# A second set of recurrence buffers for odd prefix tiles, scans in place, v decayed as it is evicted, and the prefix state kept in one PSUM bank

## The chip, the cores and the metric

The kernel runs on the 8 cores of one Trainium2 chip, one program on all. Each core has the engines TensorE (PE in the profile), VectorE (DVE), ScalarE (ACT), GpSimd (POOL) and SyncE (SP), and 16 DMA engines. The metric is the device time of the slowest core in microseconds (us).

## The reference, cut to what matters

One decoder block on x of 4 x 4096 tokens by 1024 channels, float32:

```
h  = RMSNorm(x)
[xa, ga, q, k, v, gr, sa, sb] = h @ W_in
yA = gelu(ga) * RG_LRU(causal_conv4(xa))           # gated linear recurrence over the sequence, 512 channels
yB = silu(gr) * HeadRMSNorm(Retention(rope(q), rope(k), v))   # 8 heads of 64, chunks of 128
m  = sigmoid(sa) * (yA @ W_A) + sigmoid(sb) * (yB @ W_B)
x  = x + m @ W_out
x  = x + relu(RMSNorm(x) @ W1)^2 @ W2
out = RMSNorm(x)

RG_LRU:  r, i = sigmoid(xa @ Wr + br), sigmoid(xa @ Wi + bi)      # block-diagonal, 8 blocks of 64
         a = exp(-8 r softplus(-lam));  u = sqrt(1 - a^2) * i * xa;  h_t = a_t h_(t-1) + u_t
Retention, per chunk: out = (q k^T * decay) v + q_decay q S;  S = chunk_decay S + (k k_decay)^T v
```

Both branches carry a state along the sequence: the recurrence its last h (one value per channel), retention a 64x64 matrix S per head.

## The kernel before, in words

**Split.** Each of the 4 sequences belongs to two cores, one for each half of 2048 tokens. A core first runs a *prefix* over the 2048 tokens ahead of its half (tiles 0 to 3, each of 512 tokens), only to get the two states, and then its own half (tiles 4 to 7, called main). Cores with the first half run the same prefix on zeros, and a flag of 0 or 1 multiplies the recurrence state at the end.

**A prefix tile** (functions named `prefix`, L1597 on POOL and its likes on ACT and DVE) computes, with `st` the tile and `j` or `t` one of four blocks: the projections xa (L578), k and v (L587) on PE; the convolution on ACT (L792, L800) and DVE (L1188, L1198); its bf16 cast on POOL (`conv_bf16`, L1492); the two gate matmuls (L598, L600) and their tanh on ACT (`gates`, L825 into the buffers L2, L835 into L3); `gated` on DVE (L1204); then, in the next tile's time, `decays` and `factor` on ACT (L847, L849, L857), `gated_in` on POOL (L1501), `scan` on DVE (L1215) and `carry` on POOL (L1505), which copies the last column of each scan to `hstate`. k is rotated on DVE straight from PSUM (`rope`, L1234 to L1237), v is copied out by ACT (`value`, L808) and multiplied by its decay on POOL (`decayed_v`, L1534). `kv_prefix` (L610, L611) then sums k^T v in a PSUM bank, and `state_add` on DVE (L1247, L1257) masks it and adds it to `st32`. Meanwhile the norm of the next tile is formed: squares on ACT (L766), ones-matmuls on PE (L569), and `apply_h` on DVE (L1169), eight of them, the last of which frees the tile's x buffer.

**Tile 4 starts with `first_main`**: xa, k, q and v and the gates, then the transposes `tq` (L620, L622), the projection ga (L578, weight block 1), scores, the projection gr (L587, weight block 5), and then four chunks of retention (`okv`, first matmul L646) among the sa and sb projections (L578). Each `okv` waits for the state of the one before, which passes through DVE, ACT and POOL.

**Order.** Every engine has its instructions in an order that is written out by hand (`pe_walk`, `prefix`, `first_main`, `merge`, `ffn`), and waits on semaphores. PSUM banks go round in the order of that list.

**Transfers.** Weights lie in HBM as 30 blocks of float32 (`wblk`). Three go to the on-chip ring `wring` at the start. 19 more are turned into bf16 copies in HBM (`scr`) by DMAs that POOL issues (`cast`, L1704): three in each prefix tile, three and then two in `first_main`, two in the first `merge`. They are on DMA queue q0. In a prefix tile POOL first waits for the x of tile `st + 2`, then issues the casts, and only then goes on to `conv_bf16(st, 1)`. SP issues on queue q1, in order: x of the tiles (L500, L501), rotary tables (L508), three stores `scr<-wring` (L531), and the loads `wring<-scr` (L538) of blocks for main: each waits until its slot of the ring is free and its cast has landed. Of these the first is block 1 (ga; its slot is free when xa of tile 4 is done), the second block 5 (gr; free when k of tile 4 is done), the third block 6 (sa).

**In `first_main`** POOL issues three casts after `rope("k", 4, 0)`, and the last two after `rope("q", 4, 3)`.

## Time and profile before

| | us |
|---|---|
| median of 2 runs | 1189.36 (1189.07 to 1189.64) |
| the profiled execution, its own time | 1187.97 |
| its span, slowest core (core 2) | 1186.4 |
| spans of the 8 cores | 1181.2 to 1186.4 |
| PE busy | 1034.6 (87%) |
| DVE, ACT, POOL busy | 502.6, 499.7, 441.0 |

In the profile's 40 slices, PE is busy for 6 to 8 tenths in the first ten (to about 297 us: start, prefix, first_main) and 8 to 9 tenths after. The share of time in which the 16 DMA engines are busy is 8 and 9 tenths in the same stretch, and 3 to 8 after. Prefix tiles 1, 2 and 3 begin at about 73, 120 and 160 us, tile 4 at 197 us. Times in the views are from the start of the span; the releaser behind an arrow is what ended the idle time before an instruction, inferred from semaphores.

### The profile page before, as it was taken

How to read it: one execution, taken by the hardware profiler on the slowest of the kernel's cores; microseconds unless marked ns; L12 is line 12 of the kernel's file. 1: busy time of each engine (PE TensorE's matmuls, PEld its weight loads, DVE VectorE, ACT ScalarE, POOL GpSimd, SP SyncE). 2: the span in 40 equal slices, each digit the busy share in tenths (PEclk: the TensorE clock that was granted, in tenths of full speed). 3: DMA queues.
4: the chain of work that ended last, by engine and by line, in shares of the span. 5: the costliest groups of instructions: out<-in, count | busy, mean ns of one | idle time of the engine just before them, and what ended most of it. 6: DMA issues, size and time to landing. Idle time of an engine off the chain costs nothing.

```text
span 1186.4 us, 16119 instructions; the slowest of 8 cores (1181.2 to 1186.4 us)
## 1 busy us (share of the span) xinstructions
PE 1034.6 (87%) x5021; PEld 469.7 (40%) x5120; DVE 502.6 (42%) x724; ACT 499.7 (42%) x798; POOL 441.0 (37%) x462
## 2 busy tenths in 40 slices
PE   2676678676999999989999999899999998979995
PEld 0232333233444444434444454344444543434442
DVE  2486779754356522422654233236551432330002
ACT  2484877454444543323455332234553322133201
POOL 1115426662213874202148732020487320306500
PEclk9896999789999999999999999899999999989998
DMA  7989999994473437548434466484345674523871
GB/s 168 246 117 140 187 185 155 122 160 161 129 191 131 150 106 140 133 126 294 149 136 172 86 128 151 122 304 143 143 142 98 116 168 155 199 82 141 146 139 71
DMA packets 23458, 178.95 MB, mean 151 GB/s; under 512 B 2800, under 2 KB 2928, under 8 KB 3952
## 3 DMA queue, kind: packets, MB, share of 16 engines
q0 software_dynamic: 6528, 61.35, 33.0%
q1 hardware_dynamic: 15696, 108.18, 27.7%
q10 hardware_dynamic: 1152, 8.39, 1.7%
q8 instruction: 45, 0.74, 0.3%
q14 instruction: 37, 0.30, 0.1%
HBM read 222.99 MB, written 31.46 MB: 214 GB/s over the span
## 4 chain that ended last, share of the span: by engine, by line
PE 66%; DMA 12%; issue 6%; DVE 5%; POOL 5%; ACT 5%; SPq 0%; DVEq 0%; another core or an unknown queue 0%; ACTq 0%; POOLq 0%
PE psF L708 17%; PE psF L695 15%; PE psP L578 11%; PE psP L587 7%; DMA sb_wring<-wblk 4%; PE psF L686 4%; DMA sb_x<-xt 4%; DMA sb_wring<-scr 3%; PE psX L678 2%; PE psY L678 2%; PE psS L569 2%; DVE sb_h L1169 2%; POOL sb_hid L1501 1%; PE psF L587 1%; DMA sb_R<-cstage 1%
## 5 line engine op out<-in xcount | busy, mean ns | idle before, releaser
L708 PE MATMUL psF<-sb_hid,sb_wring 128*128 128x512 bf16 x998 | 237.2, 386 | 17.1 <-DMA sb_wring<-wblk 15.6
L695 PE MATMUL psF<-sb_h,sb_wring 128*128 128x512 bf16 x999 | 233.3, 381 | 9.7 <-ACT sb_rl L950 4.0
L1575 POOL TENSOR_TENSOR sb_hid<-sb_rl 128x512 bf16<-128x512 f32 x128 | 140.3, 1098 | 205.0 <-ACT sb_rl L950 204.5
L578 PE MATMUL psP<-sb_h,sb_wring 128*128 128x512 bf16 x741 | 178.4, 389 | 25.9 <-DMA sb_wring<-wblk 11.0
L766 ACT ACTIVATE sb_sqb<-sb_x 128x512 bf16<-128x512 f32 x128 | 77.7, 626 | 179.3 <-DVE sb_x L1306 162.0
L695 PEld LDWEIGHTS psF<-sb_h,sb_wring 128*128 128x128 bf16 x1024 | 100.0, 98 | 133.5 <-issue 15.6
L587 PE MATMUL psP<-sb_wring,sb_h 128*128 128x512 bf16 x568 | 142.9, 395 | 9.6 <-DMA sb_wring<-scr 3.7
L708 PEld LDWEIGHTS psF<-sb_hid,sb_wring 128*128 128x128 bf16 x1024 | 98.9, 99 | 132.2 <-issue 25.7
L950 ACT ACTIVATE sb_rl<-psF 128x512 f32<-128x512 f32 x128 | 76.0, 596 | 149.4 <-PE psF L695 126.0
L1306 DVE TENSOR_TENSOR sb_x<-psF,sb_x 128x512 f32<-128x512 f32 x64 | 44.1, 690 | 196.5 <-PE psF L708 161.2
L578 PEld LDWEIGHTS psP<-sb_h,sb_wring 128*128 128x128 bf16 x760 | 75.0, 100 | 117.6 <-issue 35.6
L587 PEld LDWEIGHTS psP<-sb_wring,sb_h 128*128 128x128 bf16 x576 | 57.5, 101 | 81.7 <-issue 21.0
L1169 DVE SCALAR_TENSOR_TENSOR sb_h<-sb_x,sb_ca,sb_rstd 128x512 bf16<-128x512 f32 x96 | 72.9, 812 | 23.7 <-ACT sb_rstd L783 23.7
L569 PE MATMUL psS<-sb_sqb,sb_ones 128*128 128x512 bf16 x127 | 48.5, 405 | 36.2 <-ACT sb_sqb L766 35.6
L1566 POOL TENSOR_TENSOR sb_hid<-sb_hid 128x512 bf16<-128x512 f32 x32 | 40.4, 1267 | 93.2 <-DVE sb_hid L1300 93.1
L1560 POOL TENSOR_TENSOR sb_R<-sb_R,sb_sgr 128x512 bf16<-128x512 f32 x16 | 20.3, 1268 | 140.9 <-DVE sb_R L1291 140.9
L753 ACT ACT_TABLE_LOAD x45 | 57.7, 1283 | 20.4 <-PE psS L569 7.8
L943 ACT ACTIVATE sb_hid<-psP 128x512 f32<-128x512 f32 x53 | 31.3, 597 | 80.1 <-PE psP L578 72.4
L686 PE MATMUL psF<-sb_hid,sb_wring 128*128 128x512 bf16 x250 | 59.8, 379 | 2.6 <-POOL sb_hid L1566 2.3
L1300 DVE SCALAR_TENSOR_TENSOR sb_hid<-sb_hid,psX 128x512 f32<-128x512 f32 x32 | 22.0, 688 | 90.8 <-PE psX L678 82.5
L587 PE MATMUL psF<-sb_wring,sb_h 128*128 128x512 bf16 x189 | 51.4, 419 | 5.9 <-DMA sb_wring<-wblk 5.6
L569 PEld LDWEIGHTS psS<-sb_sqb,sb_ones 128*128 128x128 bf16 x128 | 12.7, 99 | 65.0 <-issue 57.3
(168 smaller groups left out, 1252.4 us busy)
## 6 DMA issues: line engine op xcount, KB each, us to landing
sb_wring<-scr SPq DMA_DIRECT2D x85, 1024.0 KB, 5.1
sb_wring<-wblk POOLq DMA_DIRECT2D x35, 1024.0 KB, 10.3
scr<-wblk POOLq DMA_DIRECT2D x19, 1024.0 KB, 23.5
sb_x<-xt SPq DMA_DIRECT2D x12, 1024.0 KB, 14.6
outT<-sb_x ACTq DMA_DIRECT2D x8, 1024.0 KB, 6.9
scr<-sb_wring SPq DMA_DIRECT2D x3, 1024.0 KB, 25.3
sb_x<-xt POOLq DMA_DIRECT2D x2, 1280.0 KB, 8.9
sb_x<-xt POOLq DMA_DIRECT2D x2, 1024.0 KB, 9.0
```

Of the source, the lines that this page charges most:

```text
L569: pe.matmul(SB_, lhsT=ones, rhs=sqb[:, k % 3, :], start=(c == 0), stop=(c == 7)).then_inc(sems["pe_st"], 1)
L578: ins = pe.matmul(out, lhsT=w3[:, c, cols], rhs=h1(st)[:, c, :], start=(c == 0), stop=(c == 7))
L587: ins = pe.matmul(out, lhsT=h1(st)[:, c, t * 128:(t + 1) * 128], rhs=w3[:, c, :], start=(c == 0), stop=(c == 7))
L678: ins = pe.matmul(out, lhsT=w[:, c, cols], rhs=y[:, c, :], start=(c == 0), stop=(c == 3))
L686: ins = pe.matmul(out, lhsT=w3[:, c, (j % 4) * 128:(j % 4 + 1) * 128], rhs=mT[:, c, :], start=(c == 0), stop=(c == 7))
L695: ins = pe.matmul(out, lhsT=w3[:, c, (u % 4) * 128:(u % 4 + 1) * 128], rhs=H[1][:, c, :], start=(c == 0), stop=(c == 7))
L708: ins = pe.matmul(out, lhsT=w3[:, f, :], rhs=hid[:, f, :], start=(f == 0), stop=(f == 31))
L753: a.preload_act_table_set(names[0])
L766: a.activation(out=sqb[:, k % 3, :], in_=xT[st % 2][:, c, :], func=AF.Square).then_inc(sems["a_sq"], 1)
L950: a.activation(out=rl[u % 2], in_=psum(("f1", st, u)), func=AF.Relu).then_inc(sems["a_rl"], 1)
L1169: v.scalar_tensor_tensor(out=dst[:, c, :], in0=xT[st % 2][:, c, :], scalar=g[:, c:c + 1], in1=rstd[0 if nm == "n2" else 1], op0=ALU.mult, ...
L1575: p.tensor_tensor(out=hid[:, u, :], in0=rl[u % 2], in1=rl[u % 2], op=ALU.mult).then_inc(sems["p_hid"], 1)
```

## The change

**Buffers.** Odd prefix tiles get their own L2 and L3 buffers (`L2o`, `L3o`, in `R` and `gg`), so `gates` of tile st waits for `gated_in` of tile st-2 (`p_um`, n-7) and for the scan of tile st-1 (`d_sc`, n-3), which reads the last column of tile st-2's buffer as its start. `carry` goes from the prefix; the flag is applied in four DVE instructions of one column. **v.** In the prefix `value` (ACT) and `decayed_v` (POOL) go; `value_decayed` on DVE reads v from PSUM and writes it decayed. **State.** `kv_prefix` adds all four tiles into one bank, the transposes' bank T, with start on the very first and stop on the very last matmul; the three `state_add` of the prefix and the one in `first_main` become one `state_start` of one instruction. **Order.** On ACT six squares stand ahead of the roots (`factor`) and not four, on PE the ones-matmuls and the gates are spread differently, on DVE all four `gated` stand behind the last k and v. No DMA is added, removed or changed in its place among its engine's instructions, except for what has left from between them.

```diff
@@ pe_walk, a prefix tile
         do("xa", st, 2)
+        stats("n1", st + 1, 2)
         do("xa", st, 3)
-        stats("n1", st + 1, 2)
+        stats("n1", st + 1, 3)
         do("k", st, 1)
-        stats("n1", st + 1, 3, 4)
+        stats("n1", st + 1, 4, 5)
         do("v", st, 1)
-        stats("n1", st + 1, 5, 6, 7)
+        stats("n1", st + 1, 6)
         do("k", st, 2)
+        stats("n1", st + 1, 7)
         do("gate", st, 0)
+        do("v", st, 2)
         do("gate", st, 1)
-        do("v", st, 2)
+        do("k", st, 3)
         do("gate", st, 2)
-        do("k", st, 3)
+        do("v", st, 3)
         do("gate", st, 3)
-        do("v", st, 3)
...
+    L2o = [R[:, i * T:(i + 1) * T] for i in (1, 2, 3, 4)]
+    L3o = [R[:, i * T:(i + 1) * T] for i in (5, 6)] + gg[0:2]
...
@@ kv_prefix
-                q.wait_ge("p_kdc", 4 * st + 4)
+                q.wait_ge("d_v", 4 * st + 4)
...
-                        pe.matmul(out[:, cols], lhsT=k_r[t][:, cols], rhs=v_t[t][:, cols], start=(t == 0), stop=False)
+                        pe.matmul(KV[:, cols], lhsT=k_r[t][:, cols], rhs=v_t[t][:, cols], start=(st == 0 and j == 0 and t == 0),
+                                  stop=False)
...
@@ gates (ACT)
                 if st <= NST:
-                    if st > 0:
-                        q.wait_ge("p_um", n - 3)
+                    if st == 1:
+
+                        q.wait_ge("p_cst", 4)
+                    elif st > 1:
+                        q.wait_ge("p_um", n - 7)
...
                 if st <= NST:
-                    if st > 0:
-                        q.wait_ge("p_hs", n - 3)
+                    if st > 1:
+
+                        q.wait_ge("d_sc", n - 3)
...
@@ DVE
+                elif st < NST:
+
+                    state = lru3(st - 1, j)[:, T - 1:T]
+                    q.wait_ge("d_sc", n - 3)
+                elif st == NST:
+                    q.wait_ge("d_flag", j + 1)
...
+            def value_decayed(st, t):
+
+                n = 4 * st + t
+                q.wait_ge("pe_v", n + 1)
+                if st > 0:
+                    q.wait_ge("pe_kv", st)
+                v.tensor_tensor(out=heads(v_t[t]), in0=heads(psum(("v", st, t))),
+                                in1=kdecN[:, n, :].unsqueeze(2).broadcast_to([128, 8, 64]),
+                                op=ALU.mult).then_inc(sems["d_v"], 1)
...
+                v.tensor_tensor(out=st32, in0=KV.rearrange("p (j n) -> p j n", j=4),
+                                in1=maskbd.rearrange("p (j n) -> p j n", j=4),
+                                op=ALU.mult).then_inc(sems["d_st"], 1)
...
@@ first_main (DVE)
-                q.wait_ge("p_hs", 4 * NST)
-                v.tensor_scalar(out=hstate, in0=hstate, scalar1=flag, scalar2=None,
-                                op0=ALU.mult).then_inc(sems["d_flag"], 1)
+
+                for j in range(4):
+                    q.wait_ge("d_sc", 4 * (NST - 1) + j + 1)
+                    v.tensor_scalar(out=hstate[:, j:j + 1], in0=lru3(st - 1, j)[:, T - 1:T], scalar1=flag, scalar2=None,
+                                    op0=ALU.mult).then_inc(sems["d_flag"], 1)
...
@@ prefix (POOL)
                 cast(PREFIX_CASTS[st])
                 conv_bf16(st, 1)
-                decayed_v(st, 0)
                 conv_bf16(st, 2)
                 conv_bf16(st, 3)
                 if st > 0:
                     for j in range(4):
                         gated_in(st - 1, j)
-                    for j in range(4):
-                        carry(st - 1, j)
-                decayed_v(st, 1)
-                decayed_v(st, 2)
-                decayed_v(st, 3)
```

How the change moves instructions at the places of which the prediction speaks. First POOL, prefix tile 3 from its three casts on to the casts of `first_main`, before (CAST is `conv_bf16`, L1534 `decayed_v`, L1501 `gated_in`, L1505 `carry`):

```order
L1704 DMA scr<-wblk 32x16384 x3
L1492 CAST sb_hid<-sb_hid 128x512
L1495 COPY sb_xa_ext<-sb_xa_ext 128x3
L1534 TENSOR_TENSOR sb_v_t<-sb_v_t,sb_ca 128x512
...
L1501 TENSOR_TENSOR sb_hid<-sb_hid 128x512 x4
L1505 COPY sb_hstate<-sb_hid 128x1 x4
L1534 TENSOR_TENSOR sb_v_t<-sb_v_t,sb_ca 128x512 x3
L1492 CAST sb_hid<-sb_hid 128x512
L1495 COPY sb_xa_ext<-sb_xa_ext 128x3
L1527 TENSOR_TENSOR sb_k_r<-sb_rt 128x512
L1704 DMA scr<-wblk 32x16384 x3
```

and now:

```order
L1725 DMA scr<-wblk 32x16384 x3
L1529 CAST sb_hid<-sb_hid 128x512
L1532 COPY sb_xa_ext<-sb_xa_ext 128x3
...
L1538 TENSOR_TENSOR sb_hid<-sb_hid 128x512 x4
L1529 CAST sb_hid<-sb_hid 128x512
L1532 COPY sb_xa_ext<-sb_xa_ext 128x3
L1564 TENSOR_TENSOR sb_k_r<-sb_rt 128x512
L1725 DMA scr<-wblk 32x16384 x3
```

The four multiplications of v and the four copies to `hstate` have left; the casts stand where they stood.

Then DVE, from the last `apply_h` (L1169) of prefix tile 3 to the first rotated q of tile 4, before:

```order
L1169 SCALAR_TENSOR_TENSOR sb_h<-sb_x,sb_ca,sb_rstd 128x512 x8
L1204 SCALAR_TENSOR_TENSOR sb_hid<-sb_hid 128x512 x2
L1234 TENSOR_TENSOR sb_k_r<-psF,sb_x 128x512
...
L1204 SCALAR_TENSOR_TENSOR sb_hid<-sb_hid 128x512 x2
L1188 SCALAR_TENSOR_TENSOR sb_hid<-sb_xa_ext,sb_ca,sb_hid 128x512
...
L1247 TENSOR_TENSOR sb_R<-psP,sb_maskbd 128x512
L1257 TENSOR_TENSOR sb_st<-sb_st,sb_R 128x512
L1234 TENSOR_TENSOR sb_sgr<-psF,sb_x 128x512
```

and now (L1270 is `value_decayed`, L1221 `gated`, L1278 `state_start`):

```order
L1186 SCALAR_TENSOR_TENSOR sb_h<-sb_x,sb_ca,sb_rstd 128x512 x8
L1270 TENSOR_TENSOR sb_v_t<-psF,sb_ca 128x512
L1258 TENSOR_TENSOR sb_k_r<-psP,sb_x 128x512
...
L1270 TENSOR_TENSOR sb_v_t<-psF,sb_ca 128x512
L1221 SCALAR_TENSOR_TENSOR sb_R<-sb_R,sb_hid 128x512 x2
L1221 SCALAR_TENSOR_TENSOR sb_gg<-sb_gg,sb_hid 128x512 x2
L1205 SCALAR_TENSOR_TENSOR sb_hid<-sb_xa_ext,sb_ca,sb_hid 128x512
...
L1278 TENSOR_TENSOR sb_st<-psT,sb_maskbd 128x512
L1258 TENSOR_TENSOR sb_sgr<-psF,sb_x 128x512
```

Two evictions of v have come in, two `gated` stand later, and of the two state instructions one is left.

## Rows read from the trace of the kernel before

**Rows 1.** Core 2, busy us by stretch: PE, PEld, DVE, ACT, POOL; clock, DMA, GB/s

```profile
120.00:160.00 40.00, 28.79 (x147) 13.11 (x148) 32.43 (x43) 30.46 (x48) 16.83 (x23) 0.96 0.97 162
...
400.00:500.00 100.00, 97.73 (x552) 46.59 (x561) 35.36 (x55) 41.19 (x68) 55.04 (x55) 1.00 0.55 124
```

**Rows 2.** Waits from 40 to 290 us: total, times, longest

```profile
POOL scr L1704 <- DMA sb_x<-xt: 61.7, 4, 20.2
```

**Rows 3.** Order of time, POOL, core 2: start, us, what, idle before and its releaser

```profile
133.22 1.54 POOL L1704 DMA_DIRECT2D scr<-wblk  x3 [10.88 <-DMA sb_x<-xt]
...
173.74 1.54 POOL L1704 DMA_DIRECT2D scr<-wblk  x3 [11.25 <-DMA sb_x<-xt]
...
175.97 1.05 POOL L1534 TENSOR_TENSOR sb_v_t<-sb_v_t,sb_ca 128x512 bf16<-128x512 bf16 x1
...
204.27 1.54 POOL L1704 DMA_DIRECT2D scr<-wblk  x3
...
241.88 1.05 POOL L1704 DMA_DIRECT2D scr<-wblk  x2
```

**Rows 4.** Order of time, DMAs that SP issues, core 2

```profile
155.96 8.03 SPq L501 DMA_DIRECT2D sb_x<-xt  x1
...
205.17 121.92 SPq L538 DMA_DIRECT2D sb_wring<-scr  x11
```

**Rows 5.** As rows 1, stretches of 5 us

```profile
145.00:150.00 5.00, 3.71 (x17) 1.74 (x18) 5.00 (x9) 3.92 (x8) 3.65 (x5) 1.00 0.98 105
...
240.00:245.00 5.00, 1.17 (x12) 0.64 (x10) 0.53 (x2) 4.97 (x8) 2.96 (x5) 0.90 1.05 274
```

**Rows 6.** Landing of the three casts issued from 204.3 to 205.3, core 2

```profile
DMA to landing us min/median/max: 18.6/26.8/36.2
```

**Rows 7.** Landing of block 1 (ga), issued at 205.17, core 2

```profile
DMA to landing us min/median/max: 39.8/39.8/39.8
```

**Rows 8.** Order of time, PE, core 2, prefix tile 3 and first_main

```profile
175.26 0.59 PE L569 MATMUL psS<-sb_sqb,sb_ones 128*128 128x512 bf16 x1 [4.01 <-ACT sb_sqb L766]
...
224.59 0.59 PE L600 MATMUL psY<-sb_hid,sb_wibd 128*128 128x512 bf16 x1 [7.97 <-ACT sb_hid L835]
...
245.21 3.57 PE L578 MATMUL psP<-sb_h,sb_wring 128*128 128x512 bf16 x8 [4.04 <-DMA sb_wring<-scr]
...
266.96 0.23 PE L646 MATMUL psP<-sb_stbf,sb_R 128*128 128x128 bf16 x1
```

**Rows 9.** Order of time, ACT, core 2, first_main

```profile
223.76 0.69 ACT L835 ACTIVATE sb_hid<-psY,sb_small 128x512 f32<-128x512 f32 x1 [6.56 <-POOL sb_hstate L1505]
```

**Rows 10.** Order of time, DVE, core 2, first_main

```profile
216.35 2.75 DVE L1215 TENSOR_TENSOR_SCAN sb_hid<-sb_L,sb_hstate,sb_hid 128x512 f32<-128x512 f32 x2
...
238.72 0.22 DVE L1349 TENSOR_SCALAR sb_hstate<-sb_hstate,sb_ca 128x4 f32<-128x4 f32 x1
```

**Rows 11.** Order of time, DVE, core 2, end of prefix tile 3

```profile
196.34 0.68 DVE L1234 TENSOR_TENSOR sb_k_r<-psF,sb_x 128x512 bf16<-128x512 f32 x1
```

**Rows 12.** Order of time, PE, core 4, first_main

```profile
256.45 0.38 PE L620 MATMUL psT<-sb_ident,sb_q_r 128*128 128x128 bf16 x4 [3.57 <-DVE sb_R L1273]
256.89 2.99 PE L587 MATMUL psP<-sb_wring,sb_h 128*128 128x512 bf16 x8
...
265.91 0.23 PE L646 MATMUL psP<-sb_stbf,sb_R 128*128 128x128 bf16 x1
```

**Rows 13.** Block 1 (ga) of core 4: span, issue and landing

```profile
core 4 of [0, 1, 2, 3, 4, 5, 6, 7], span 1186.1 us
...
L538 SPq DMA_DIRECT2D sb_wring<-scr x1: 320/320/320, 208.0 to 208.0; - x1
...
DMA to landing us min/median/max: 35.7/35.7/35.7
```

**Rows 14.** Block 5 (gr) of core 4: issue and landing

```profile
L538 SPq DMA_DIRECT2D sb_wring<-scr x1: 319/319/319, 238.9 to 238.9; - x1
...
DMA to landing us min/median/max: 8.0/8.0/8.0
```

More of the change, by code:

```diff
@@ L253, in lru, with lru2, lru3 @@
         return four[j] if st <= NST else two[j % 2]
+    L2o = [R[:, i * T:(i + 1) * T] for i in (1, 2, 3, 4)]
+    L3o = [R[:, i * T:(i + 1) * T] for i in (5, 6)] + gg[0:2]
+    def lru2(st, j):
+        return L2o[j] if st < NST and st % 2 else lru(L2d, L22, st, j)
+    def lru3(st, j):
+        return L3o[j] if st < NST and st % 2 else lru(L3d, L32, st, j)
     kvt = R[:, 0:T].rearrange("p (j n) -> p j n", j=4)
@@ L369, in build_nc @@
             fill("X" if kind == "pa" else "Y", (kind, st, i))
-        elif kind in ("tq", "ty"):
+        elif kind in ("tq", "ty") or kind == "kvp" and st == 0:
             fill("T", (kind, st, i))
@@ L602, in kv_prefix @@
             def kv_prefix(st):
-                q.wait_ge("p_kdc", 4 * st + 4)
+                q.wait_ge("d_v", 4 * st + 4)
                 q.wait_ge("d_rope", rope_no["k", st, 3] + 1)
-                out = two(("kvp", st, 0))
                 for j in range(4):
@@ L609, in kv_prefix @@
                     for t in range(4):
-                        pe.matmul(out[:, cols], lhsT=k_r[t][:, cols], rhs=v_t[t][:, cols], start=(t == 0), stop=False)
-                        ins = pe.matmul(out[:, cols], lhsT=q_r[t][:, cols], rhs=v_t[t][:, cols], start=False,
-                                        stop=(t == 3))
+                        pe.matmul(KV[:, cols], lhsT=k_r[t][:, cols], rhs=v_t[t][:, cols], start=(st == 0 and j == 0 and t == 0),
+                                  stop=False)
+                        ins = pe.matmul(KV[:, cols], lhsT=q_r[t][:, cols], rhs=v_t[t][:, cols], start=False,
+                                        stop=(st == NST - 1 and j == 3 and t == 3))
                 ins.then_inc(sems["pe_kv"], 1)
@@ L1207, in scan @@
             def scan(st, j):
-                n, L3 = 4 * st + j, lru(L3d, L32, st, j)
+                n, L3 = 4 * st + j, lru3(st, j)
                 q.wait_ge("p_um", n + 1)
                 q.wait_ge("a_a", n + 1)
-                if st > 0:
-                    q.wait_ge("p_hs", n - 3)
-                if st == NST:
-                    q.wait_ge("d_flag", 1)
-                v.tensor_tensor_scan(out=L3, data0=lru(L4d, L4b, st, j), data1=L3, initial=hstate[:, j:j + 1],
+                state = hstate[:, j:j + 1]
+                if st == 0:
+                    q.wait_ge("d_zero", 5)
+                elif st < NST:
[3 more added lines that the diff above has]
+                    q.wait_ge("d_flag", j + 1)
+                else:
+                    q.wait_ge("p_hs", n - 3 - 4 * NST)
+                v.tensor_tensor_scan(out=L3, data0=lru(L4d, L4b, st, j), data1=L3, initial=state,
                                      op0=ALU.mult, op1=ALU.add).then_inc(sems["d_sc"], 1)
@@ L1322, in prefix @@
                     apply_h("n1", st + 1, c)
-                gated(st, 0)
-                gated(st, 1)
+                value_decayed(st, 2)
                 rope("k", st, 3)
-                gated(st, 2)
-                gated(st, 3)
+                value_decayed(st, 3)
+                for j in range(4):
+                    gated(st, j)
             def first_main(st):
@@ L1347, in first_main @@
                 rope("k", st, 3)
-                q.wait_ge("p_hs", 4 * NST)
-                v.tensor_scalar(out=hstate, in0=hstate, scalar1=flag, scalar2=None,
-                                op0=ALU.mult).then_inc(sems["d_flag"], 1)
+                for j in range(4):
+                    q.wait_ge("d_sc", 4 * (NST - 1) + j + 1)
+                    v.tensor_scalar(out=hstate[:, j:j + 1], in0=lru3(st - 1, j)[:, T - 1:T], scalar1=flag, scalar2=None,
+                                    op0=ALU.mult).then_inc(sems["d_flag"], 1)
                 rope("q", st, 3)
@@ L1608, in first_main @@
                 gated_in(st - 1, 3)
-                for j in range(4):
-                    carry(st - 1, j)
                 rope("q", st, 1)
```

106 lines of the change are left out of this document (46 added, 60 removed).

## The prediction, made before the changed kernel had run

> **What bounds the kernel now.** I read the busy times by stretch first. From 400 to 500 us PE is busy for 97.7 of 100 us; in a prefix tile it is 28.8 of 40, while the DMA engines show 0.97 [rows 1]. So the time after about 310 us follows PE, the change does not touch it, and only the first 310 us can answer to it. There no compute engine is full either (DVE 32.4, ACT 30.5 of 40), so something is waited for. The table of waits names it: POOL sat for 61.7 us in four waits ahead of its casts, for x of a later tile [rows 2].
>
> The order of time on POOL gives the rhythm. The casts of prefix tile 2 go out at 133.22 and those of tile 3 at 173.74, 40.5 us apart, each as soon as x has landed [rows 3]. While casts run, the engines are at 0.98 and move 105 GB/s [rows 5], and the casts of 204.27 land 8 to 10 us apart, the last after 36.2 us, at 241.5 [rows 6]. The x load that POOL waits for was issued at 155.96, 18 us before it landed at 173.7, and SP stood for 8.03 us in that one issue [rows 4]. Without casts about 274 GB/s go through [rows 5], so 2 MB of x need some 8 us. **A tile's 40 us are therefore three casts of 10 us and an x load of 8 to 10 us, in series**, for a load moves little while casts are queued. The clearest case is block 1 (ga): issued at 205.17, it lands 39.8 us later, at 245.0, 3.5 us after the last of the casts that were queued a microsecond before it [rows 4, 6, 7].
>
> **The change, part by part. Prefix tiles.** The loop that repeats is: x lands, POOL issues casts, casts run, x runs. The compute chain enters it only through the issue of x, which waits for the last `apply_h`. The x of 155.96 had its casts still running for some 9 us (last x landing 173.7 less 8 us of transfer), so compute has 9 us to spare per tile. What the change does inside is all covered by these 9 us and by the idle time of DVE, ACT and POOL:
> - POOL loses four multiplications of v, of which one (1.05 us) stood between the casts and the first scan: the chain to `apply_h` is 1 us shorter [rows 3]. `carry` goes too, which only waited for scans.
> - DVE gains four evictions of v. The nearest row is the first instruction of a k rotation, also one 128x512 read of PSUM times a broadcast, to bf16: 0.68 us [rows 11]. That is 2.7 us per tile, less two instructions of the state at about the same price, 1.4 us: +1.3 us on an engine that is busy for 32.4 of 40 us [rows 1]. Two of the four stand in its wait for `gated_in`, so 1.4 us fall behind `apply_h`.
> - Six squares ahead of the roots take away a wait of PE of 4.0 us per tile [rows 8], and the second buffers take away waits of the gates. PE reaches the next tile's xa sooner and waits for h there.
>
> Sum for the prefix: 0 us, with bounds of -1 (the multiplication, were the loop of compute) and +1.4 (DVE's work behind `apply_h`). If the 9 us of cover were gone, each of these would count three times.
>
> **First_main, the gates.** The tanh into L3 of block 0 started at 223.76, released by POOL's copy of the state [rows 9]; the scan behind that copy is the first of the pair that starts at 216.35 and takes 2.75 us, so it ends at about 217.7 [rows 10]. Now the tanh waits for the scan alone: 223.8 - 217.7 = 6.1 us earlier. Against that, DVE's queue before the scans has two evictions of v more (1.4 us) and one state instruction less (0.7): the scan comes 0.7 us later. PE, which had stood for 7.97 us [rows 8], gets on 5.4 us earlier and, as the rest up to q and v of tile 4 is one stretch of matmuls, stays so. Later DVE flags are four instructions at up to 0.22 us for one [rows 10]: +0.7 us at most, on the last q only.
>
> **What that triggers.** POOL's last two casts stand right behind the last rotated q. They went out at 241.88 [rows 3], just after the casts before them had landed at 241.5; now it is 241.9 - 5.4 = 236.5, while those still run. In the gap the loads had the engines to themselves: 240 to 245 us shows 274 GB/s [rows 5]. On core 4 block 1 was issued at 208.0 and landed at 243.7 [rows 13], block 5 (gr) was issued at 238.9 and landed 8.0 us later, at 246.9 [rows 14]. Now two casts of 9.9 us follow without a gap, up to 241.5 + 19.8 = 261.3 on core 2, about 263 on core 4. Under casts 1 MB took 35.7 us [rows 13], so block 5 gets some 0.45 MB in 17 us and the other 0.6 MB in 2 us after: it lands at about 264.5. PE began gr at 256.89 [rows 12]; it now begins at 264.5: **7.6 us later**, and the first retention matmul at 265.91 + 7.6 = 273.5. From there the chain through the state paces `first_main`, so the shift stays to the end. That PE was 5.4 us early before is lost in the wait for block 1. Nothing is won back at the end of the casts either, since the blocks behind then arrive before PE asks.
>
> Here the rule of another page would change the sum. The rows show a load of 1 MB held for 36 to 40 us by casts [rows 7, 13], so the sum lets it through only slowly. The Trainium skill (DMA: Bandwidth & Descriptors, section "Anatomy of one DMA — SWDGE (gpsimd) path", Arbitration) says that each DMA engine goes round the queues and drains "a whole packet", about 9 to 17 descriptors, before it switches. By that rule a block would pass within a turn or two, and the sum would end at 1184 and not 1196.7. The trace does not agree: block 1 landed after 39.8 us. It is the fourth case below.
>
> Slowest core, with core 4's span of 1186.1 [rows 13]: 1186.1 + 7.6 = 1193.7. The profiled execution took 1187.97 for a span of 1186.4, and stands 1.4 us under the median of 1189.36; so the time is 1193.7 + 1.6 + 1.4 = **1196.7 us, 0.6% slower**.
>
> **The rivals.**
> - *The gap stays.* A cast needs time from its issue to its first bytes: those of 241.88 left the loads at 274 GB/s until 245 [rows 3, 5], 3 us or more. With 5 us of that, issued at 236.5 they begin at 241.5, and gr lands almost as before. Then PE keeps part of what it won: its second transposes waited for 3.57 us for DVE [rows 12], a chain that starts with the last q and is 5.4 us earlier. Time 1189.4 less 0 to 3.6, say **1187**. Against it: the casts of 204.27 joined those before them without a loss in their landings [rows 6].
> - *Block 1 is caught too.* On core 2 it landed at 245.0, in the gap [rows 7]. If it lies wholly behind the two casts, it arrives at 261.3 + 3 = 264 and not 245.2 [rows 8], ga and gr run behind it (gr with its scores took 265.91 - 256.89 = 9.0 us from a standing start [rows 12]; twice that less half a us is 17.5), and the first retention matmul comes at 281.5 and not 266.96: 14.5 us on core 2's 1186.4, or **1204**. It needs one core on which earlier transfers are late, as core 2 here.
> - *The prefix gets shorter*, since what PE and the gates wait for was compute after all: up to 40 - 28.8 = 11 us in each of tiles 1, 2, 3, less a little: 30 us, **1159**. This is the case of faster by over 2%. It needs x to land earlier, and the waits for x speak against it [rows 2, 4].
> - *Whole blocks pass between casts*: blocks 1 and 5 are there when PE wants them, all 5.4 us reach the retention chain: **1184**. Against it speak the landings [rows 7, 13].
> - *The change does not do what it says*: the gates of a tile still wait for scans of the tile before (they now read its last column), so the second L3 buffer frees little; that is in the sum.
>
> **How the numbers follow.** Forecast case (1193 to 1200) 0.53; gap stays (1186 to 1190) 0.25; block 1 caught (1204) 0.12; whole blocks 0.05; prefix shorter 0.02; 0.03 for something slower by over 2% that I don't see, as scans or evictions on DVE that cost double and use up the 9 us. The range of 8 in 10 takes the first two and most of the third: 1185 to 1204. A measurement of this kernel can tell 2% (24 us) from no change: faster 0.03, same 0.94, slower 0.03.
>
> **What the profile after would show.** Casts in the prefix still about 40 us apart, POOL still some 60 us in waits for x (prefix step). The tanh into L3 of tile 4 released by DVE's scan at about 218.5, the gate matmul of rows 8 at about 219 and not 224.59 (gates step). The last casts issued at 236 to 237 and moving bytes without a gap, gr started at 260 or later with a wait for `wring<-scr` in front, the first retention matmul at 272 or later (DMA step). A gap with over 250 GB/s before the last casts, or gr started before 257, says the gap stays. Casts of the prefix closer than 38 us would make the whole reading wrong.

## The result, and the profile after

| | before | after |
|---|---|---|
| median, us | 1189.6 (6 runs, 1188.6 to 1206.5) | 1207.6 (7 runs, 1205.4 to 1210.4) |
| slowest core's span in the profiled run | 1186.4 (core 2) | 1205.9 (core 7) |
| spans of the 8 cores | 1181.2 to 1186.4 | 1188.9 to 1205.9 |

The changed kernel is **slower by 1.5%**: ratio 1.0152, 95% interval 1.0137 to 1.0167. That is less than the 2% that the prediction took as the limit of a change, and clear of noise. The prediction said 1197 with a range of 1185 to 1204, so the time lies outside. Ratios, here and below, leave out slow executions (one die behind the other at a lower clock, or over 1.5% above the fastest of the same kernel), as the one of 1206.5 us, while medians and ranges hold all.

POOL's part of the order of time (core 7; start, us, what, idle before and its releaser) answers to [rows 3]. The waits for x and the distance of the prefix casts are as before (40.8 us). The last two casts go out 32.5 us behind the first of the three of 206.36; before it was 37.6.

```profile
135.63 1.53 POOL L1725 DMA_DIRECT2D scr<-wblk  x3 [11.14 <-DMA sb_x<-xt]
176.44 1.53 POOL L1725 DMA_DIRECT2D scr<-wblk  x3 [12.18 <-DMA sb_x<-xt]
206.36 1.53 POOL L1725 DMA_DIRECT2D scr<-wblk  x3
238.87 1.04 POOL L1725 DMA_DIRECT2D scr<-wblk  x2
```

The waits from 40 to 290 us, as [rows 2] (total, times, longest):

```profile
POOL scr L1725 <- DMA sb_x<-xt: 61.1, 4, 19.3
```

The issue and landing of block 1 (ga) and of block 5 (gr) on core 7, as [rows 7] and [rows 14]: 60.7 us where it was 39.8, and 35.1 us where it was 8.0 on core 4.

```profile
L553 SPq DMA_DIRECT2D sb_wring<-scr x1: 319/319/319, 205.9 to 205.9; - x1
...
DMA to landing us min/median/max: 60.7/60.7/60.7
...
L553 SPq DMA_DIRECT2D sb_wring<-scr x1: 319/319/319, 234.4 to 234.4; - x1
...
DMA to landing us min/median/max: 35.1/35.1/35.1
```

PE in `first_main` on core 7, as [rows 8]. The last transposes ahead of ga start at 237.53; then PE stands for 28.69 us for block 1, where before it stood for 4.04 on core 2 and for 0.39 on core 7. The first eight matmuls after that take 3.57 us, the ones behind them 1.89. The first retention matmul starts at 284.38; on the same core it was 265.3 before.

```profile
237.53 0.39 PE L635 MATMUL psT<-sb_ident,sb_q_r 128*128 128x128 bf16 x4
...
266.83 3.57 PE L593 MATMUL psP<-sb_h,sb_wring 128*128 128x512 bf16 x8 [28.69 <-DMA sb_wring<-scr]
...
284.38 0.23 PE L661 MATMUL psP<-sb_stbf,sb_R 128*128 128x128 bf16 x1
```

The busy times by 5 us on core 7 (columns as in [rows 1]) show the engines standing. What was 274 GB/s from 240 to 245 on core 2 [rows 5] is 131 now, and such a rate only comes back at 265:

```profile
240.00:245.00 5.00, 0.00 (x0) 0.00 (x0) 2.01 (x2) 4.11 (x7) 3.51 (x3) 0.61 0.72 131
245.00:250.00 5.00, 0.00 (x0) 0.00 (x0) 5.00 (x4) 0.00 (x0) 5.00 (x3) 0.50 0.97 120
...
255.00:260.00 5.00, 0.00 (x0) 0.00 (x0) 0.00 (x0) 0.00 (x0) 0.00 (x0) 0.50 1.02 136
...
265.00:270.00 5.00, 3.17 (x8) 1.20 (x9) 0.00 (x0) 0.00 (x0) 0.00 (x0) 0.50 0.98 298
```

Cores 0, 3 and 4 look like core 7 (block 1 lands 59 to 61 us after its issue; spans 1200.3 to 1201.6). On cores 1, 2 and 5 block 1 lands 37 to 43 us after its issue, ga starts no later than it did on them before, and only block 5 is held. Core 6 lies between: its block 1 lands after 44 us, and ga starts 7.7 us later than before. PE of core 5, the fastest:

```profile
core 5 of [0, 1, 2, 3, 4, 5, 6, 7], span 1188.9 us
...
257.93 3.57 PE L602 MATMUL psP<-sb_wring,sb_h 128*128 128x512 bf16 x8 [12.21 <-DMA sb_wring<-scr]
268.13 0.23 PE L661 MATMUL psP<-sb_stbf,sb_R 128*128 128x128 bf16 x1
```

The step that the change sped up is there too. ACT, core 7, against [rows 9]: the tanh into L3 waits for DVE's scan, and comes 14.2 us behind the casts of 206.36, where it was 19.5 behind those of 204.27 on core 2.

```profile
220.60 0.69 ACT L852 ACTIVATE sb_hid<-psY,sb_small 128x512 f32<-128x512 f32 x1 [4.56 <-DVE sb_R L1239]
```

### The profile page after: what moved, and what is told of

It is laid out like the page before. It is cut to its first block, busy times and chain, and to the rows that moved or that the text cites. A ratio compares the mean times of both kernels' runs of the same rounds, so it can differ in the third digit from the quotient of the medians.

```text
span 1205.9 us, 16117 instructions; the slowest of 8 cores (1188.9 to 1205.9 us)
## 1 busy us (share of the span) xinstructions
PE 1045.9 (87%) x5120; PEld 470.2 (39%) x5120; DVE 506.1 (42%) x735; ACT 491.2 (41%) x782; POOL 410.8 (34%) x430
## 3 DMA queue, kind: packets, MB, share of 16 engines
q0 software_dynamic: 6528, 61.35, 32.5%
## 4 chain that ended last, share of the span: by engine, by line
PE 67%; DMA 10%; DVE 5%; issue 5%; ACT 5%; POOL 4%; another core or an unknown queue 2%; SPq 0%; DVEq 0%; ACTq 0%; POOLq 0%
PE psF L723 16%; PE psF L710 15%; PE psP L593 12%; PE psP L602 7%; DMA sb_wring<-wblk 5%; PE psF L701 4%; DMA sb_x<-xt 4%; PE psX L693 2%; PE psY L693 2%; PE psS L584 2%; PE psF L602 2%; PE psF L593 1%; DVE sb_h L1186 1%; POOL sb_R L1538 1%
## 5 line engine op out<-in xcount | busy, mean ns | idle before, releaser
L723 PE MATMUL psF<-sb_hid,sb_wring 128*128 128x512 bf16 x1024 | 239.8, 386 | 12.9 <-DMA sb_wring<-wblk 12.9
L710 PE MATMUL psF<-sb_h,sb_wring 128*128 128x512 bf16 x1024 | 236.2, 383 | 8.2 <-DVE sb_h L1186 3.9
L593 PE MATMUL psP<-sb_h,sb_wring 128*128 128x512 bf16 x760 | 183.0, 391 | 49.7 <-DMA sb_wring<-scr 28.7
L1604 POOL TENSOR_TENSOR sb_hid<-sb_rl 128x512 bf16<-128x512 f32 x128 | 140.2, 1097 | 207.2 <-ACT sb_rl L973 204.3
L1186 DVE SCALAR_TENSOR_TENSOR sb_h<-sb_x,sb_ca,sb_rstd 128x512 bf16<-128x512 f32 x96 | 67.6, 758 | 25.0 <-ACT sb_rstd L798 25.0
L701 PE MATMUL psF<-sb_hid,sb_wring 128*128 128x512 bf16 x256 | 60.5, 379 | 2.7 <-POOL sb_hid L1595 2.7
L1529 POOL CAST sb_hid<-sb_hid 128x512 bf16<-128x512 f32 x20 | 13.4, 670 | 89.0 <-DVE sb_hid L1215 88.8
```

What stands on the lines that cost most here:

```text
L593: ins = pe.matmul(out, lhsT=w3[:, c, cols], rhs=h1(st)[:, c, :], start=(c == 0), stop=(c == 7))
L701: ins = pe.matmul(out, lhsT=w3[:, c, (j % 4) * 128:(j % 4 + 1) * 128], rhs=mT[:, c, :], start=(c == 0), stop=(c == 7))
L710: ins = pe.matmul(out, lhsT=w3[:, c, (u % 4) * 128:(u % 4 + 1) * 128], rhs=H[1][:, c, :], start=(c == 0), stop=(c == 7))
L723: ins = pe.matmul(out, lhsT=w3[:, f, :], rhs=hid[:, f, :], start=(f == 0), stop=(f == 31))
L1186: v.scalar_tensor_tensor(out=dst[:, c, :], in0=xT[st % 2][:, c, :], scalar=g[:, c:c + 1], in1=rstd[0 if nm == "n2" else 1], op0=ALU.mult, ...
L1604: p.tensor_tensor(out=hid[:, u, :], in0=rl[u % 2], in1=rl[u % 2], op=ALU.mult).then_inc(sems["p_hid"], 1)
```

## The experiments

Theory Q (queue): the last two casts, issued earlier, join the running ones, and blocks 1 and 5 are held behind them. Rival C (compute): something in the added DVE work or the new order costs the time. The reference of each ratio is the unchanged kernel, timed on the same chip; its median was 1187.9 to 1192.1 in the four groups.

### Moving the last two casts

**The changed kernel, last casts late.** In `first_main` on POOL:

```diff
                 rope("q", st, 3)
-                cast(2)
...
                     lru_out(st, j)
+                for b in (5, 6):
+                    q.wait_ge(*w_place[NST, b][1:])
+                cast(2)
```

> The changed kernel with one edit: the last two casts of first_main leave their place behind the last rotated q (238.9 us in its profile) and stand behind the four products for yA, after a wait for the landing of blocks 5 (gr) and 6 (sa). Theory Q (queue): all of the loss comes from those two casts joining the casts before them, so that blocks 1 and 5 land 20 us late. Then block 1 lands at 245 to 247 and not 266.6, the first retention matmul on the slowest core comes at 263 to 266 and not 284.4, and the time is 1187 to 1190. Rival C (compute): the loss comes from DVE's evictions of v, the new order or a colder PE in the prefix; then the first retention matmul stays after 278 even with the blocks there, and the time is 1203 or more.

Measured: 1187.4 us (10 runs), ratio 0.9967 (0.994 to 0.9994). This is as theory Q had it: 20 us are gone with two instructions moved and nothing of the computation touched. On the slowest core, 1, PE still waits for block 1, held by the three casts of 203.80 alone:

```profile
246.81 3.57 PE L593 MATMUL psP<-sb_h,sb_wring 128*128 128x512 bf16 x8 [11.24 <-DMA sb_wring<-scr]
...
264.55 0.23 PE L661 MATMUL psP<-sb_stbf,sb_R 128*128 128x128 bf16 x1
```

**Before, five casts at once.** 
```diff
                 rope("k", st, 0)
-                cast(3)
+                cast(5)
...
                 rope("q", st, 3)
-                cast(2)
```

> The kernel before with one edit: first_main issues its five casts together, in the place of the first three (204 us), nothing for POOL behind the last rotated q. Theory Q: the gap from 241.5 to 245 goes, blocks 1 and 5 land 15 to 20 us later, the first retention matmul at 280 to 285 and not 267, time 1203 to 1209, though no compute instruction has moved. Rival C: 1187 to 1191.

Measured: 1202.2 us (4 runs), ratio 1.0103 (1.0073 to 1.0132), just under the 1203 that theory Q set as its least. The old compute code shows the new kernel's wait, on core 5:

```profile
204.52 2.50 POOL L1703 DMA_DIRECT2D scr<-wblk  x5
...
262.15 3.57 PE L578 MATMUL psP<-sb_h,sb_wring 128*128 128x512 bf16 x8 [20.94 <-DMA sb_wring<-scr]
```

**Before, last casts late**, the same edit as in the first run.

> The kernel before with the same edit as e1 (last two casts behind the products for yA and the landing of blocks 5 and 6). Theory Q: block 5 no longer shares its time with casts, at most 4 us are won: 1185 to 1190. Against e1 this tells what the rest of the change is worth once the casts do no harm: by theory Q 0 to 3 us, since block 1 still lands behind the casts of 204 us. Rival C: e1 15 us or more over this one.

Measured: 1189.3 us (11 runs), ratio 0.9969 (0.9943 to 0.9995). The gap that before had by luck of its order is worth as much, within 0.3%, as casts that really wait. Between the two kernels with late casts there are 2 us by the medians and nothing by the ratios: PE of the changed one stands for 8.4 to 13.1 us ahead of ga on every core, for block 1 behind the three casts of about 200 us, and so, as the traces read, loses what it had won.

**After, the gates held.** The tanh into L3 of tile 4 waits for all four `gated_in` of the tile before again, as POOL's copy made it:

```diff
                 if st <= NST:
+                    if st == NST:
+                        q.wait_ge("p_um", 4 * NST)
                     if st > 1:
                         q.wait_ge("d_sc", n - 3)
```

> The changed kernel with one wait more: in first_main the tanh into L3 waits until POOL has done all four gated_in of tile 3, about as late as the copies of the state that it waited for before. Nothing of the prefix or of the casts' order is touched. Theory Q: PE, the last rotated q and the last two casts go back by 2 to 4 us, so the casts are issued about when those before them land and part of the gap is back: 1188 to 1200, and block 1 lands before 250. Rival C: 1205 or more, a wait has been added.

Measured: 1200.5 us (4 runs), ratio 1.0091 (1.0057 to 1.0125): later gates make the kernel 7 us faster (half a us above the range that was given). The last casts go out 36.8 us behind the first of the three on the slowest core, 0, where in the changed kernel it was 32.4 and before 37.6 (core 2). That freed block 1 on every core (it lands 36.9 to 46.8 us after its issue), and block 5 on one of them, not on the others:

```profile
263.65 3.57 PE L602 MATMUL psP<-sb_wring,sb_h 128*128 128x512 bf16 x8 [7.96 <-DMA sb_wring<-scr]
```

These four settle it for Q against C: the loss follows the place of the casts and not the code of the engines.

### What paces a prefix tile

**Two casts per tile**, in the changed kernel and in before:

```diff
-PREFIX_CASTS = (3, 3, 3, 3)
+PREFIX_CASTS = (3, 2, 2, 2)
...
                 rope("q", st, 3)
-                cast(2)
...
                     ret_gate(st, t)
+                    cast(1)
...
-                    if st == NST and j in (0, 4):
+                    if st == NST and j in (0, 2, 4):
                         cast(1)
```

> After with (3, 2, 2, 2) casts in the prefix tiles; three casts stay at their place in first_main, the two behind the last rotated q are gone; one cast follows each of the four ret_gate of first_main, three stand in the first merge. Theory Q (a prefix tile is its casts of 10 us each and an x of 8 to 10 us, in series): with two casts the transfers take 30 us per tile and compute becomes the bound, at DVE's 32 to 34 us; tiles 1, 2 and 3 are 5 to 7 us shorter each, POOL's waits for x fall from 61 to under 25 us, and nothing is lost later since the DMA share is 0.17 from 280 to 320 us. Against the run with the last two casts late (1187): 1166 to 1172. Rival (the 40 us of a tile are compute): 1185 to 1189.

> Before with the same moves of casts. It shows what the change's compute side is worth where transfers no longer pace the prefix. By the working of the prediction: POOL's multiplication of v stands in the chain (1 us per tile), DVE gains 1.3 us per tile, so the two together are within 4 us of the changed kernel with the same casts: 1166 to 1176. If the waits that the second buffers take away had been paid behind the transfers, before is slower by 2 to 4 us in each of three tiles: 1174 to 1184. If DVE is the bound, before is faster by 4 us.

Measured: 1197.7 us (7 runs, ratio 1.0078, 1.005 to 1.0106) and 1208.2 us (4 runs, 1.0162, 1.0126 to 1.0197). Both theories missed on the time. The changed kernel is 10 us ahead of before here, more than the 4 us that were allowed. POOL's waits for x fell, though not under 25 us as Q said:

```profile
POOL scr L1725 <- DMA sb_x<-xt: 36.1, 4, 18.0
```

But the prefix hardly got shorter: the first transposes of tile 4 start at 228.2 (median of the cores). With three casts in every prefix tile it is 231.5 where the casts of `first_main` stand at the same place (last casts late) and 229.2 where they stand behind block 1 (below). So 1 to 3 us are won where theory Q had 15 to 21. With 10 us less of transfers per tile, a tile still takes 39 us. And the casts that went behind `first_main` are missing there, on core 7:

```profile
341.39 6.41 PE L701 MATMUL psF<-sb_hid,sb_wring 128*128 128x512 bf16 x16 [15.90 <-DMA sb_wring<-scr]
```

**The same, block 1 first**, on top of the edit above:

```diff
                 rope("k", st, 0)
-                cast(3)
...
                 rope("k", st, 1)
+                q.wait_ge(*w_place[NST, 1][1:])
+                cast(2)
...
-                    if st == NST and j in (0, 2, 4):
+                    if st == NST and j in (0, 2, 4, 6):
                         cast(1)
```

> After as in the first of these kernels, but in first_main POOL waits for block 1 to land and then issues two casts and not three (behind the second rotated k), one behind each ret_gate, four in the first merge. Theory Q: block 1 no longer stands behind three casts, it lands within 10 to 15 us of its issue, before the transposes; block 5 is issued while two casts run and lands 3 us behind them. PE's wait ahead of ga goes (4 to 6 us on a late core): 3 to 6 us faster than the first of these kernels. Rival: ga did not wait any more, no difference.

Measured: 1206.0 us (4 runs), ratio 1.0138 (1.0098 to 1.0179). Missed: the wait ahead of ga is gone, but on the slowest core PE stands at L701 for 14.72 and 7.16 us. The low DMA share of 280 to 320 us is not free time: what is cast there is wanted by 350.

### A place for the casts that holds nothing

**The changed kernel, block 1 first**, twelve casts in the prefix as before:

```diff
                 rope("k", st, 0)
-                cast(3)
...
                 rope("k", st, 1)
+                q.wait_ge(*w_place[NST, 1][1:])
+                cast(2)
...
                 rope("q", st, 3)
-                cast(2)
...
                     ret_gate(st, t)
+                    if t < 3:
+                        cast(1)
```

> After with all twelve casts in the prefix, and in first_main as in the kernel before it: two casts behind the landing of block 1, then one behind each of the first three ret_gate, two in merge as they were. Prefix as in the changed kernel, first_main without block 1 or 5 behind five casts: block 1 lands before 222, gr starts right behind ga, the first retention matmul on the slowest core at 253 to 258 and not 264.5: 1179 to 1184. Against the fourth kernel here with two casts per prefix tile it shows the prefix alone. Rival: casts one by one hold the loads of blocks 8 to 11 and give it back, 1187 or more.

Measured: 1182.9 us (8 runs), ratio 0.9948 (0.9927 to 0.997). It was run again in one group with three others: before with the same edit; the changed kernel with it and the gates held as above; and with it and this, which undoes the use of the second L2 buffer:

```diff
                     if st == 1:
                         q.wait_ge("p_cst", 4)
-                    elif st > 1:
-                        q.wait_ge("p_um", n - 7)
+                    if st > 0:
+                        q.wait_ge("p_um", n - 3)
```

> The changed kernel with block 1 first once more, on the same chip as the other three, for their comparison: 1181 to 1185, first retention matmul at 250 to 256.

> Before, with the same places for its casts as the changed kernel with block 1 first: two casts behind the landing of block 1, one behind each of the first three ret_gate. It shows what the change is worth where no load of first_main is held. Theory Q with the gates step of the prediction (PE reaches the transposes some 5 us earlier with the change): before gives 1183 + 5 = 1187 to 1190. With two casts per prefix tile the changed kernel came to the transposes 5 to 10 us ahead of before, over all cores; if all of that stays, before gives 1190 to 1193. Rival (the change is worth nothing, loads were all): 1182 to 1184.

> The changed kernel with block 1 first, but the tanh into L3 of tile 4 waits again for all four gated_in of the tile before, as the copy by POOL made it wait. One part of the change is undone, and no cast stands behind it that could hold a load. Theory Q: PE reaches the transposes 3 to 5 us later, and here, other than with all casts at their place, later is slower: 1185 to 1188. If the first retention matmul is set by something else (the loads, DVE), no difference: 1182 to 1184.

> The changed kernel with block 1 first, but the tanh into L2 waits for gated_in of the tile before (and not of the one before that) in tiles 1 to 4: the second L2 buffer is not used as such. It shows where the gain per prefix tile comes from. If that wait is what kept the gates of before late, each of four tiles loses 1 to 2 us: 1187 to 1191. By the prediction, which gave these buffers no time of their own since gated_in of the tile before is done long before the gates: 1182 to 1185, no difference.

| with block 1 first | us (runs) | ratio to before | transposes of tile 4, median of cores |
|---|---|---|---|
| changed kernel | 1181.7 (8) | 0.9914 (0.9882 to 0.9946) | 229.2 |
| before | 1189.5 (12) | 0.9993 (0.9969 to 1.0017) | 238.3 |
| changed, gates held | 1186.0 (12) | 0.9952 (0.9929 to 0.9975) | 236.1 |
| changed, L2 held | 1180.2 (7) | 0.9915 (0.9884 to 0.9946) | 229.1 |

The changed kernel with block 1 first beats both kernels, by 0.9% and 0.5% against before in its two groups. **The change is worth 8 us** here, where no load of `first_main` is held, and its order of casts made it lose 18. Where block 1 still stood behind three casts (late casts, above), the change was worth 0 to 2 us. Here later gates are slower, the reverse of the fourth run: 4.3 us by the medians, though the two intervals overlap a little. The second L2 buffer by itself is worth nothing (1180.2 against 1181.7). In the changed kernel (core 0) and in before (core 7), ACT at the same step; the casts of prefix tile 3 went out at 171.93 and 171.25:

```profile
216.07 0.69 ACT L852 ACTIVATE sb_hid<-psY,sb_small 128x512 f32<-128x512 f32 x1 [4.55 <-DVE sb_R L1239]
```

```profile
225.06 0.69 ACT L835 ACTIVATE sb_hid<-psY,sb_small 128x512 f32<-128x512 f32 x1 [6.58 <-POOL sb_hstate L1505]
```

### Why block 1 was held on four cores and not on the others

On the four cores the small rotary load that stands ahead of block 1 on SP's queue, issued at 194 to 198, landed at 239.7 to 244.7; on the other four it landed at 201.9 to 231.3. Before showed the same on cores 1 and 2 (42.3 and 43.6 us to landing; 14.1 on core 3), and had the gap to recover. Ahead of the rotary load stand three stores `scr<-wring`. The last of them landed at 222.9 to 224.8 on the four cores and at 201.7 to 206.2 on the others. The four are also the later one in each pair of neighbouring cores (0 and 1, 2 and 3, and so on): their casts of prefix tile 2 went out at 131.7 to 135.6, those of their neighbours at 124.3 to 127.9. Before shows such a split too, with cores 1, 2, 4 and 7 behind.

The run with five casts at once gives a second case, in the old code. On cores 1, 2, 4, 5 and 6 the rotary load took 47.6 to 58.8 us to land and block 1 took 55.2 to 57.3; on cores 0, 3 and 7 it was 13.1 to 14.0 and 39.4 to 41.0. Core 4 is ahead of its neighbour there and held all the same, so being late is not the whole of it.

The trace counts packets, the pieces in which a DMA engine moves data, and these show what the stuck load costs. q0 has the casts, q1 what SP issues; the columns are packets, MB and the share of 16 engines' time. First core 7 of the changed kernel from 208 to 238 us, then core 5 from 204 to 230:

```profile
q0 software_dynamic: 147, 3.24, 94.6%
q1 hardware_dynamic: 148, 0.53, 5.8%
...
q0 software_dynamic: 112, 2.62, 89.7%
q1 hardware_dynamic: 108, 0.88, 16.9%
```

While casts run, both queues get about the same number of packets, and a packet of the casts is the larger. (It is so within 7 packets on seven cores; on core 6 some 100 small ones went through between 204 and 208.) Two casts alone are 96 packets (before, core 2, 245 to 275 us), so three are about 144. A rotary load of 256 KB and a block of 1 MB are both 144 packets, as the run below shows on core 4, from 200.3 to 208.1 and from 208.2 to 215.9 us:

```profile
q1 hardware_dynamic: 144, 0.26, 14.0%
...
q1 hardware_dynamic: 144, 1.05, 59.7%
```

So three casts let about one block of SP's queue pass, or one rotary load. On core 5 the rotary load was through at 201.9 and block 1 had these packets (0.88 MB). On core 7 the rest of the stores and the rotary load had them (0.53 MB), and block 1 was left for the two casts that came next. **Stores early**, on SP:

```diff
             load_x(4)
+            for s, b in enumerate((0, 3, 4)):
+                q.wait_ge(f"l_s{s}", 16)
+                sync.dma_start(out=scr[b], in_=wring[:, s, :]).then_inc(sems[f"l_c{b}"], 16)
...
             load_rotary(4)
-            for s, b in enumerate((0, 3, 4)):
-                q.wait_ge(f"l_s{s}", 16)
-                sync.dma_start(out=scr[b], in_=wring[:, s, :]).then_inc(sems[f"l_c{b}"], 16)
```

> After, with the three stores of 1 MB that SP issues ahead of block 1 moved forward by one prefix tile (behind the x of 114 us and not behind the x of 155 us). In the changed kernel block 1 was held until after the last casts on cores 0, 3, 4 and 7, and on these the small rotary load ahead of it on the same queue, issued at 193.6 to 198, landed only at 239.7 to 244.7; on the others it landed at 201.9 to 231.3. Theory S (what stands ahead of block 1 on SP's queue decides which cores are caught): with the stores gone from there the rotary load lands by 231 and block 1 by 248 on every core; block 5 is still caught by the last two casts, so the slowest core's first retention matmul comes at 268 to 272 as on cores 1, 2 and 5, and the time is 1196 to 1200. Rival T (it is the casts of POOL alone, the queue ahead does not matter): cores are caught as before, 1205 to 1209. Either way the x of 155 us may land some us later, up to 3 us per run.

Measured: 1190.1 us (10 runs), ratio 0.9988 (0.9961 to 1.0014). The time is 6 us under the range of theory S, which had block 1 free and block 5 still held. Neither is held: on core 4 the rotary load and block 1 now land

```profile
L523 SPq DMA_DIRECT2D sb_x<-xt x1: 328/328/328, 200.3 to 200.3; - x1
DMA to landing us min/median/max: 7.8/7.8/7.8
...
L553 SPq DMA_DIRECT2D sb_wring<-scr x1: 326/326/326, 208.2 to 208.2; - x1
DMA to landing us min/median/max: 7.5/7.5/7.5
```

No core is caught, though the last casts still join the running ones there (241.1 against a landing at 243.5). Block 5, issued at 235.6, lands at 246.9 with block 1 out of its way. The bound on the side effect (3 us) was too small: DVE waits for rotary tables in tile 3, and PE reaches the transposes 7 us later than with the stores in their place.

```profile
170.78 0.69 DVE L1258 TENSOR_TENSOR sb_k_r<-psP,sb_x 128x512 bf16<-128x512 f32 x1 [7.87 <-DMA sb_x<-xt]
```

The run changed two things at once: the stores are gone from the queue, and the casts of tile 3 have landed (207.3, core 4) before block 1 is issued at 208.2. Which of the two frees block 1 here, this run does not tell apart. That what stands ahead on SP's queue matters is carried by the packets and landings above.

**Block 1 first and stores early** together, both edits as above:

> The changed kernel with block 1 first, and the same three stores moved forward by one prefix tile. By theory S block 1 and block 5 of first_main, which it already lands at 205 to 212 and 230 to 245, come no later, and PE does not wait for them: no gain beyond 2 us, 1180 to 1183. If the stores in tile 2 hold the x of tile 5, up to 1186.

Measured: 1189.5 us (10 runs), ratio 0.9978 (0.9944 to 1.0011): over the 1180 to 1186 that were given and by the ratios 4 to 8 us worse than with the stores in their place: the same delay of the prefix (DVE waits for 8.9 us) with no held load to win back.

**The last casts behind block 1**, the changed kernel with one wait more on POOL:

```diff
                 rope("q", st, 3)
+                q.wait_ge(*w_place[NST, 1][1:])
                 cast(2)
```

> After, the last two casts stay behind the last rotated q, but POOL waits there for block 1 to land. Block 1 can then not be caught, block 5 is (its load is issued at 224 to 234, the casts at once behind block 1). This is the forecast case of the prediction on every core: block 5 lands 20 us behind the landing of block 1 plus 2 to 4, first retention matmul at 268 to 276 on a late core, 1197 to 1202. Rival (block 5 has its 1 MB through in the few us before the first bytes of the casts): lands within 6 us of block 1, 1187 to 1191.

Measured: 1194.5 us (10 runs), ratio 1.0018 (0.9993 to 1.0044), between the two ranges. With one wait that keeps the last casts off block 1, and nothing else, 1.3% of the 1.5% are gone. The rival was right on the transfer: on core 3 block 1 lands at 243.2 and block 5 at 246.4, before the casts take hold. What is left is lost, as the trace reads, on POOL: its wait of 11.30 us in front of the casts holds the `gated_in` and `decayed_k` queued behind it; PE then waits for DVE, not for a block:

```profile
243.71 1.04 POOL L1726 DMA_DIRECT2D scr<-wblk  x2 [11.30 <-DMA sb_wring<-scr]
...
258.00 0.38 PE L635 MATMUL psT<-sb_ident,sb_q_r 128*128 128x128 bf16 x4 [4.47 <-DVE sb_R L1309]
```

## Why the prediction was wrong, step by step

- **Prefix: 0 us.** The sum held: casts 40.8 us apart, 61.1 us of waits for x. Its reason did not. "Compute has 9 us to spare" was read from an x that landed late, but with a third of the casts gone (two per tile) a tile kept its 39 us. What else a tile does takes about as long as its transfers, so taking away transfers alone won 1 to 3 us in the whole prefix. Taking away compute alone was not tried. That the sum was 0 is no proof of the cover it named.
- **Gates: 5.4 us earlier.** The mechanism was right, the tanh is released by the scan. The size was short: PE reaches the transposes 9 us earlier in like conditions (238.3 against 229.2), and 8 us of that come through to the time. The step took the scan as 0.7 us later; in the pair of traces above it starts at 214.71 instead of 217.62, and POOL starts `gated_in` of tile 3 at 209.59 instead of 214.18. Holding the gates gives 4.3 of the 8 us back; which part of the change brings the rest was not tried.
- **The last casts at 236.5, joining the running ones.** Right: 229.0 to 238.9 over the cores, and while the casts before them run on each.
- **Block 5 lands at 264.5, 7.6 us late.** This is the step that failed. It left the landing of block 1 where it was (243.7 on core 4, [rows 13]), though by its own sum the last casts go out before that, and charged only block 5. On cores 0, 3, 4 and 7 block 1 was held as well (59.3 to 60.7 us to landing), PE stood for 28.7 to 29.6 us, and the first retention matmul of core 7 moved by 19.1 us, not 7.6. On cores 1, 2 and 5 the forecast case is what happened: block 5 at 257.7 to 259.9, first retention matmul at 268.1 to 269.1, spans 1188.9 to 1195.3, near the 1193.7 that the sum gave for a span. But the metric is the slowest core.
- **The case "block 1 is caught too"** was the right mechanism with a chance of 0.12, and its 14.5 us were worked out for core 2. It asked for one core whose earlier transfers are late. Before already had two cores with a rotary load stuck for 42 and 44 us; with eight cores that each can be caught, this case had to be the forecast, and its price taken from the latest core. What came on top: from the first retention matmul to the first matmul of the merge it is 45.1 us on core 7, and was 41.8 before. The granted clock from 295 to 300 us is 0.59 there. That the clock makes the difference is likely, and not shown by itself.
- **Whole blocks pass between casts**: its effect fell clearly, by 60.7 us for 1 MB. The rule it was drawn from did not fall. The Trainium skill (DMA: Bandwidth & Descriptors, section "Queues, rings and completion order") says that a DMA engine goes round the queues and drains a whole packet from one before it switches, and the trace agrees, with 148 packets of loads beside 147 of casts. "Within a turn or two" was wrong, and so was "the trace does not agree": a block is 144 packets, or 9 for each of 16 engines, and waits for a packet of the casts each time. **The gap stays** fell in its effect, though its premise holds: the run with the casts behind block 1 shows block 5 through in 3.2 us before new casts take hold, on engines that run no others.

## What to carry to other kernels

When a change makes an engine reach a DMA issue earlier, ask which transfers had lived in the gap ahead of that issue, and price the case in which all of them are held, on the latest core and not on the profiled one; the metric takes the maximum over cores. If a gap is needed, make it explicit, with the bulk transfers behind a wait for the urgent ones, placed where nothing urgent is queued behind the wait. Count what stands ahead of an urgent load on its own queue as well, in packets and not in bytes. And where two resources need about the same time in a stage, relieving one alone gives little (1 to 3 us here for 10 us less of transfers per tile): test the cover by taking the covering work away before you call it slack.

## What the runs showed of the hardware

- A load of 1 MB issued within 1.5 us of casts DRAM to DRAM landed after 7.5 us where the engines had just run empty (stores early, core 4). It landed after 36.7 us beside three casts, and two more at the end, with its own queue clear (changed kernel, core 5), and after 60.7 us where a rotary load and stores were ahead of it and two more casts ran in full before it (changed kernel, core 7).
- Beside casts, the queue of the loads gets one packet for each of theirs (148 to 147 in 30 us on core 7; 144 to 144 on core 0 from 206 to 236). A load of 256 KB in small packets, 144 of them, holds the queue as long as one of 1 MB.
- In the traces of before and of the changed kernel one core of each neighbouring pair issues the casts of prefix tile 2 some 7 to 10 us behind the other, and it is not always the same one. Why was not tried.
- PE's granted clock fell to 0.50 (1.2 GHz) while it stood from 240 to 265 us. It stayed at 0.50 from 265 to 270, in which the first eight matmuls after the wait took 3.57 us instead of 1.89, and was at 0.82 from 270 to 275.
- The chain of retention chunks is not of one length. In the changed kernel with block 1 first it takes 41.8 us from the first retention matmul to the merge on core 0, and 44.6 on core 1, which had come from the first transposes to that matmul in 22.2 us instead of 23.9. From 260 to 265 us, in the second, the clock was 0.57, and a group of eight that takes 1.89 us at full clock took 3.59:

```profile
259.38 3.59 PE L593 MATMUL psP<-sb_h,sb_wring 128*128 128x512 bf16 x8
...
260.00:265.00 5.00, 5.00 (x27) 2.60 (x26) 1.49 (x3) 1.18 (x2) 0.62 (x1) 0.57 0.53 115
```
